# Output projection by token tiles from a split w_out kept on chip, with each tile's routing between later matmuls

## What was changed

The output projection takes tokens tile by tile. Both halves of w_out are split once into resident buffers (`wo`, 64 KB of each partition); tiles 0 and 1 go together while the splits are made, then tile 2 and tile 3. Between their matmuls TensorE transposes the rows of h of earlier tiles, makes their logits, the counts of earlier tokens and their part of the row table. Transposes take h before its norm: the gain is folded into the router's weights, the row's factor is applied to the logits, and the expert rows get their gain when they are moved out of PSUM after the gather, now by VectorE instead of ScalarE. Logits come with the tokens on the partitions, so that the transposed copy and the folding matmuls go. The normed rows are made one tile at a time by ScalarE in a single buffer `hn2`, each after the last one's store has landed. The SBUF places of the slots move: experts 0 to 2 are loaded when they were, then expert 3, w1 and w3 of expert 4 and w2 of expert 5 after the last matmul of the projection, the rest after the routing. The gather now waits itself for the last store of the normed rows.

```diff
+RT = 2 * NE + EXPERTS - NE
...
-    mgT = [sb(f"mgT_{n}", [P, KD, SEQ], 124 + 16 * h, F32R) for h, n in enumerate(("hi", "lo"))]
+    mgT = sb("mgT", [P, NT, 2, KD, P], 127.75, F32R)
+    wo_at = ((11, 66), (111.75, 50))
+    wo = [[sb(f"wo{c}{n}", [P, KD, 512], wo_at[c][h], F32R) for h, n in enumerate(("hi", "lo"))] for c in range(2)]
...
+    h2T = [sb(f"h2T{b}", [P, KD, P], 127.75 + 4 * b) for b in range(2)]
+    hn2 = sb("hn2", [P, D], 135.75)
...
-    wslot_at = (159.75, 183.75, 87.75, 111.75, 135.75, 63.75)
-    w13 = [sb(f"w13_{s}", [P, 2, 2, 4 * F], at) for s, at in enumerate(wslot_at)]
-    w2s = [sb(f"w2s_{s}", [P, 2, D], at + 16) for s, at in enumerate(wslot_at)]
+    w13_at = (159.75, 183.75, 87.75, 111.75, 63.75, 127.75)
+    w2s_at = (175.75, 199.75, 103.75, 151.75, 79.75, 143.75)
+    w13 = [sb(f"w13_{s}", [P, 2, 2, 4 * F], at) for s, at in enumerate(w13_at)]
+    w2s = [sb(f"w2s_{s}", [P, 2, D], at) for s, at in enumerate(w2s_at)]
...
+    OUT0 = 4 * NT
+    OUT_ORDER = ((0, 0), (1, 0), (0, 1), (1, 1), (2, 0), (2, 1), (3, 0), (3, 1))
+    OUT_BANK = ((0, 1), (2, 3), (0, 1), (2, 3))
+    LOGIT_BANK = (6, 6, 0, 1)
...
+                    (gain_r[:, :], norm_ffn_g[0].rearrange("(k p) -> p k", p=P)),
+                    (gain_x[:, :, :], norm_ffn_g[0].rearrange("(h p c) -> p c h", h=2, c=4)),
...
-            sp.dma_start(gain_ffn[:, :], norm_ffn_g.to_broadcast([P, D])).then_inc(ld_gf, 16)
...
-            sp.wait_ge(acc_done, 6 * NT)
-            for s in range(3, RING - 1):
-                load_expert(s, s)
...
-            load_up(RING - 1, RING - 1)
+            sp.wait_ge(acc_done, OUT0 + 2 * NT)
+            load_expert(3, 3)
+            load_up(4, 4)
+            load_down(5, 5)
             sp.wait_ge(weights_in, 1)
...
-            load_down(RING - 1, RING - 1)
+            sp.wait_ge(st_hn2, 16 * NT)
+            load_up(5, 5)
+            sp.wait_ge(kept_ok, 1)
+            load_down(4, 4)
...
+            def wout_high(c, kp):
+                act.activation(wo[c][0][:, 2 * kp:2 * kp + 2, :], land_e[c][:, 2 * kp:2 * kp + 2, :],
+                               ACT.Copy).then_inc(wout_hi, 1)
...
+            def half_squares(n, sums):
+                i, c = OUT_ORDER[n]
+                act.wait_ge(h2_ok, n + 1)
+                ins = act.activation(ps[6 if i == NT - 1 else 7][:, :], h2[:, i, 512 * c:512 * (c + 1)], ACT.Square,
+                                     accum_out=ss2[:, c, i:i + 1])
+                if sums:
+                    ins.then_inc(sq_sum, 1)
+                else:
+                    link(ins)
+            def turned_rows(i, half):
+                act.wait_ge(t2_done, 2 * i + half + 1)
+                if i >= 2:
+                    act.wait_ge(lg_done, i - 1)
+                act.activation(h2T[i % 2][:, 4 * half:4 * half + 4, :].rearrange("p k t -> p (k t)"),
+                               ps[(4, 2)[i == 1] + half][:, :], ACT.Copy).then_inc(t2_ev, 1)
+            def factors(g):
+                act.wait_ge(var_ok, 6 + g)
+                cols = (slice(0, 2), slice(2, 3), slice(3, 4))[g]
+                estimate(rstd[:, cols], nw1[:, cols])
+            def normed_rows(i, g):
+                act.wait_ge(rstd_ok, 2 + g)
+                if i:
+                    act.wait_ge(st_hn2, 16 * i)
+                act.activation(hn2[:, :], h2[:, i, :], ACT.Copy, scale=rstd[:, i:i + 1]).then_inc(rt_ok, 1)
+                act.wait_ge(rt_ok, i + 1)
+                act.dma_start(hn2_rows[2 * P * i:2 * P * (i + 1), :].rearrange("(p h) d -> p (h d)", h=2),
+                              hn2[:, :]).then_inc(st_hn2, 16)
+            for n in range(4):
+                half_squares(n, n == 3)
+            for half in range(2):
+                turned_rows(0, half)
+            factors(0)
+            for half in range(2):
+                turned_rows(1, half)
+            normed_rows(0, 0)
+            normed_rows(1, 0)
+            for n in (4, 5):
+                half_squares(n, n == 5)
+            for half in range(2):
+                turned_rows(2, half)
+            factors(1)
+            normed_rows(2, 1)
+            half_squares(6, False)
+            turned_rows(3, 0)
+            half_squares(7, True)
+            turned_rows(3, 1)
+            factors(2)
+            normed_rows(3, 2)
+            for s in range(ROWS):
+                last = act.activation(xg[s][:, :], cst[:, 0:512], ACT.Copy, scale=0.0)
+            last.then_inc(zeroed, 1)
             load_table(ACT.Exp)
             act.wait_ge(exp_in, 1)
...
+            act.activation(gex[:, :, :], gex[:, :, :], ACT.Exp)
             act.activation(p2[:, :], p2[:, :], ACT.Exp).then_inc(exp_out, 1)
             load_table(ACT.Sigmoid)
...
+            act.wait_ge(tab_done, 2)
+            act.activation(vals_kept[:, :, :, :].rearrange("p a v e -> p (a v e)"),
+                           vals[:, :, :, :].bitcast(F32).rearrange("p a v e -> p (a v e)"), ACT.Copy).then_inc(kept_ok, 1)
...
+            def wout_low(c, kp):
+                dve.wait_ge(wout_hi, 4 * c + kp + 1)
+                at = (slice(None), slice(2 * kp, 2 * kp + 2), slice(None))
+                tt(wo[c][1][at], land_e[c][at], wo[c][0][at].bitcast(F32), ALU.subtract).then_inc(wout_lo, 1)
...
-                tt(mgT[1][:, c, :], mg[c % 2][:, :], mgT[0][:, c, :].bitcast(F32), ALU.subtract).then_inc(mg_lo, 1)
...
+            def residual(n):
+                i, c = OUT_ORDER[n]
+                dve.wait_ge(acc_done, OUT0 + n + 1)
+                half = h2[:, i, 512 * c:512 * (c + 1)]
+                tt(half, half, ps[OUT_BANK[i][c]][:, :], ALU.add).then_inc(h2_ok, 1)
...
-                    stt(hn2[:, i, cols], h2[:, i, cols], rstd[:, i:i + 1], gain_ffn[:, cols],
...
+                tt(mgT[:, :, 1, c, :], mg[c % 2][:, :].rearrange("p (i t) -> p i t", i=NT),
...
+            def choose(i0, i1):
+                tiles, n = range(i0, i1), i1 - i0
+                at = slice(i0, i1)
+                dve.wait_ge(lg_done, i1)
+                for i in tiles:
+                    last = stt(lg[:, i, :], ps[LOGIT_BANK[i]][:, RT * i:RT * (i + 1)], rstd[:, i:i + 1], bias_rt[:, :], ALU.mult, ALU.add)
+                link(last)
+                top8(topg, lg, tiles)
...
+                              bc(cst[:, c0 + 2 * i0:c0 + 2 * i1].unsqueeze(2), [P, 2 * n, EXPERTS]), ALU.mult)
+                link(last)
+            def ranks(i0, i1, g):
+                dve.wait_ge(before_done, g + 1)
+                for i in range(i0, i1):
+                    before = ps[LOGIT_BANK[i]][:, RT * NT + EXPERTS * i:RT * NT + EXPERTS * (i + 1)]
+                    last = tt(pickc[:, 2 * i:2 * i + 2, :], pick[:, 2 * i:2 * i + 2, :],
+                              bc(before.unsqueeze(1), [P, 2, EXPERTS]), ALU.mult)
+                link(last)
+                ik = slice(2 * i0, 2 * i1)
+                link(dve.reduce_sum(rank[:, ik], pickc[:, ik, :], axis=AX.X))
+                tt(rank1[:, ik, :], bc(cst[:, C_SLOT:C_SLOT + P].unsqueeze(1), [P, 2 * (i1 - i0), P]),
+                   bc(rank[:, ik].unsqueeze(2), [P, 2 * (i1 - i0), P]), ALU.is_equal).then_inc(tab_in, 1)
+            for c in range(2):
+                for kp in range(1 - c, 4):
+                    wout_low(c, kp)
+            dve.wait_ge(ld_h2, 16 * NT)
+            for n in range(4):
+                residual(n)
             norm_factors(0)
...
+            choose(0, 2)
+            residual(4)
+            residual(5)
             norm_factors(1)
...
+            ranks(0, 2, 0)
+            choose(2, 3)
+            residual(6)
+            ranks(2, 3, 1)
+            residual(7)
+            norm_factors(2)
+            choose(3, 4)
+            ranks(3, 4, 2)
...
+            def x_ev(e, b):
+                dve.wait_ge(t_done, e + 1)
+                tt(xT[b][:, :].rearrange("p (c h t) -> p c h t", c=4, h=2), ps[b][:, :].rearrange("p (c h t) -> p c h t", c=4, h=2),
+                   bc(gain_x[:, :, :].unsqueeze(3), [P, 4, 2, CAP]), ALU.mult).then_inc(t_ev, 1)
...
-            accumulate(N_MOV_B, (mgT, 0), 4, ready=lambda k: pe.wait_ge(mg_lo, k + 1))
-            accumulate(N_MOV_B + 4, (mgT, 0), 0)
...
+            def out_step(i, c, k):
+                return split_mm(ps[OUT_BANK[i][c]][:, :], [mgT[:, i, h, k, :] for h in range(2)],
+                                [wo[c][h][:, k, :] for h in range(2)], k == 0, k == KD - 1)
+            for c in range(2):
+                for kp in range(4):
+                    pe.wait_ge(wout_lo, 4 * c + kp + 1)
+                    steps = [(k2, i) for k2 in range(2) for i in range(2)]
+                    for k2, i in steps if kp < 3 else sorted(steps, key=lambda step: step[1]):
+                        k = 2 * kp + k2
+                        if c == 0 and i == 0:
+                            pe.wait_ge(mg_lo, k + 1)
+                        last = out_step(i, c, k)
+                        if k == KD - 1:
```

(150 more changed lines are left out.)

206 lines of the change are left out of this document (67 added, 139 removed).

## What the kernel has to compute

```python
merged = gates[:, :, 0] * y_attn + gates[:, :, 1] * y_pool
h = h + merged @ w_out[l]
hn = rmsnorm(h, norm_ffn_g[l]).reshape(B * L, D_MODEL)
y_ffn = hierarchical_moe(hn, w_group[l], b_group[l], w_router[l], b_router[l], w1[l], w3[l], w2[l])
h = h + y_ffn.reshape(B, L, D_MODEL)

def hierarchical_moe(x2, ...):
    g_prob = softmax(x2 @ w_group + b_group);  g_top, g_idx = top_k(g_prob, 1)
    e_logits = x2 @ w_router + b_router                       # 4 groups x 8 experts
    e_top, e_idx = top_k(softmax(e_logits of group g_idx), 2)
    e_w = e_top / sum(e_top) * g_top
    for each expert e: y += (silu(x2 @ w1[e]) * (x2 @ w3[e]) * e_w[e]) @ w2[e]
```

## Baseline

| | |
|---|---|
| device time, median of 3 | 671.71 us (671.49 to 672.34) |
| the profiled execution's own time | 670.95 us |
| its span | 669.1 us |
| mean granted clock of TensorE | 0.966 |
| TensorE matmul busy (PE) | 602.8 us (90%) |
| VectorE / ScalarE / GpSimd busy | 264.5 / 211.2 / 91.6 us |
| HBM read / written | 147.56 MB / 16.27 MB |

### Profiler output for the unedited kernel

One profiled execution on the slowest core, in us unless ns is written; L12 is line 12 of the kernel. 1 busy time (PEld: TensorE's weight loads), 2 busy tenths in 40 slices (PEclk: granted clock), 3 DMA queues, 4 the chain that ended last, 5 costly groups with the idle time before them and its releaser, 6 DMA issues.

```text
span 669.1 us, 9481 instructions
## 1 busy us (share of the span) xinstructions
PE 602.8 (90%) x3448; PEld 409.2 (61%) x3448; DVE 264.5 (40%) x579; ACT 211.2 (32%) x387; POOL 91.6 (14%) x145
## 2 busy tenths in 40 slices
PE   2699999999999999999999975999999988877885
PEld 1685888876767676778888653555545544444442
DVE  3733433266666656667733562111111111111116
ACT  5531432404444444364422550222212221111110
POOL 3100000000000000000000003233333432222200
PEclk9999999999999999989999985999989998889998
DMA  7792640012422155122379495999999999999956
GB/s 253 201 259 73 211 177 0 1 46 36 84 57 95 63 95 188 63 63 63 113 300 410 146 407 195 372 407 407 406 408 408 406 406 409 407 408 406 401 226 262
DMA packets 61661, 156.19 MB, mean 233 GB/s; under 512 B 10804, under 2 KB 23604, under 8 KB 61632
## 3 DMA queue, kind: packets, MB, share of 16 engines
q1 hardware_dynamic: 56096, 145.49, 59.4%
q0 software_dynamic: 4960, 8.23, 3.3%
q10 hardware_dynamic: 576, 2.10, 0.8%
HBM read 147.56 MB, written 16.27 MB: 245 GB/s over the span
## 4 chain that ended last, share of the span: by engine, by line
PE 64%; DMA 19%; DVE 5%; SPq 5%; issue 4%; ACT 3%; POOL 1%; POOLq 0%; DVEq 0%; ACTq 0%
PE ps L1371 39%; DMA w<-in_w 10%; DMA xg<-hn_rows,ixg 7%; PE ps L1657 5%; PE ps L1687 4%; SPq L495 4%; PE ps L1544 3%; PE ps L1472 2%; PE ps L1488 2%; PE ps L1640 2%; DMA xin<-in_x 1%; PE ps L1427 1%; ACT probs L791 1%; PE ps L1718 1%; PE ps L1455 1%
## 5 line engine op out<-in xcount | busy, mean ns | idle before, releaser
L1657 PE MATMUL ps<-w,xT 128*64 128x256 f32 x1024 | 126.7, 398 | 20.7 <-DMA w<-in_w 19.2
L1657 PEld LDWEIGHTS ps<-w,xT 128*64 128x64 f32 x1024 | 77.5, 143 | 76.5 <-issue 38.4
L1303 DVE SCALAR_TENSOR_TENSOR hh<-ps,gcol,ex 128x128 f32<-128x128 f32 x32 | 11.2, 351 | 143.7 <-ACT ex L921 143.7
L1687 PE MATMUL ps<-w2s,hhT 128*64 128x512 f32 x240 | 60.9, 630 | 0.0
L917 ACT ACTIVATE xT<-ps 128x512 f32<-128x512 f32 x32 | 19.1, 597 | 116.5 <-PE ps L1640 116.5
L617 POOL DMA_INDIRECT xg<-hn_rows,ixg x32 | 33.7, 1053 | 25.4 <-POOL ixg L614 25.4
L630 POOL DMA_INDIRECT y_rows<-ye,ixs x30 | 30.9, 1029 | 25.2 <-POOL ixs L627 23.1
L1306 DVE COPY hhT<-ps 128x128 f32<-128x128 f32 x32 | 9.3, 292 | 60.8 <-PE ps L1677 59.6
L1640 PE MATMUL ps<-cst,xg 128*128 128x128 f32 x128 | 23.5, 309 | 9.0 <-DMA xg<-hn_rows,ixg 8.8
L932 ACT ACTIVATE ye<-ps 128x512 f32<-128x512 f32 x30 | 17.9, 597 | 41.9 <-PE ps L1687 41.9
L791 ACT ACTIVATE probs<-sc,nmx 128x144 f32<-128x144 f32 (+3 forms) x32 | 18.1, 568 | 36.0 <-DVE nmx L1086 36.0
(11 more groups left out here) (293 smaller groups left out, 1168.9 us busy)
## 6 DMA issues: line engine op xcount, KB each, us to landing
w<-in_w SPq DMA_DIRECT2D x128, 512.0 KB, 15.6
w2s<-in_w SPq DMA_DIRECT2D x32, 1024.0 KB, 18.2
land_b<-in_w_in SPq DMA_DIRECT2D x4, 2048.0 KB, 18.8
land_s<-in_w_in SPq DMA_DIRECT2D x8, 1024.0 KB, 10.4
y_rows<-zero_rows SPq DMA_DIRECT2D x8, 512.0 KB, 6.7
land_e<-in_w_out SPq DMA_DIRECT2D x2, 2048.0 KB, 8.9
yfin<-y_rows SPq DMA_DIRECT2D x8, 512.0 KB, 7.5
nfb<-nf_rows SPq DMA_DIRECT2D x4, 528.0 KB, 4.4
```

The costliest lines, as they stand in the source:

```text
L1657: last = mm(ps[2 + b][CAP * fh:CAP * (fh + 1), 0:2 * P].rearrange("p (w f) -> p w f", w=2), held, w13[s][:, :, h, k:k + P], start=c == 0 a ...
L1687: last = mm(ps[6 + b][CAP * dh:CAP * (dh + 1), :], hhT[b][:, CAP * j:CAP * (j + 1)], w2s[s][:, j, 512 * dh:512 * (dh + 1)], start=j == 0, ...
```

## A guess before measuring

Bounds: TensorE to 376.2 us, 27.3 us of routing, then expert weights at some 407 GB/s. Terms +8 - 3.9 - 10.2 + (1 to 4) gave -5 to -2 us, taken as -3.5: 668.2 us, range 663 to 673.

## On the chip

Slower: a run takes 0.75% more time than it did.

| | before | after |
|---|---|---|
| device time, median, us | 672.37 | 678.93 |
| ratio to before, 95% interval | | 1.0075 (1.005 to 1.0101) |
| profiled execution's own time, us | 670.95 | 677.9 |
| its span, us | 669.1 | 676.1 |
| TensorE matmul busy, us | 602.8 | 602.8 |

The change made the kernel slower by 0.75%, 5 us by the ratio, 6.6 us between the medians and 7.0 us between the two profiled executions. The prediction had been 668.2 us. One of the eight executions of the changed kernel took 1490.44 us; the ratio leaves it out, and without it the median is 678.88 us.

What follows compares the result with a forecast made beforehand.

Steps and rivals of the forecast that it cites:

- The projection would end near 384.5 to 386 us: Output projection on TensorE: about 6 us of transposes and logits plus 2 us of small matmuls added, no wait counted.
- Logits at 1.00 us a tile: Router logits on TensorE among the projection matmuls, priced at 1.00 us for each of three tiles.
- The tail from the projection to the first gather: Routing of one tile: 10 us to its row table, as much or more to its store's landing; gather near 399.5 us.
- The weight stream pays 8 us: Expert weights: +8 us for the later request, -3.9 us earlier hn2 stores, -10.2 us idle time, 1 to 4 us left standing.
- the 4 us by which the gather was forecast earlier: First gather after the routing: forecast to start near 399.5 us instead of 403.46 us.
- The strongest way to the other side: Between tiles: VectorE's chain or ScalarE's store waits hold TensorE 6 us or more, about 675 us; slower had chance 0.15.
- The moved copy (ScalarE to VectorE) is hidden: Expert stage: the copy moved to VectorE, about 0.6 us an expert, was claimed to be hidden under the weights.

## Review

### Why the prediction was wrong

The main cause of the measured +0.75% is TensorE's time in the output projection. From the first projection matmul to the last it grew from 43.7 to 60.1 us, 16.4 us, while the tail from there to the first gather shrank only by 11.2 us. Of the 16.4 us, 6.65 us go with two waits of TensorE for VectorE (2.3 and 2.6 us) and the lower clock behind one of them (1.8 us): with both taken away the stage took 53.5 us and the kernel 669.98 us, ratio to before 0.9965 (0.9944 to 0.9986), instead of 1.0075 (1.005 to 1.0101). So without the waits the change is a gain of 0.35%, and the waits turn it into a loss.

Point by point:

- *The projection would end near 384.5 to 386 us.* This step failed: it ended at 394.9 us. The sum had put 8 us of transposes, logits and small matmuls into the stage and no wait. The extra work was 9.8 us (53.5 - 43.7, measured without the waits), so that term was 1.8 us too small, and the merge ended 1.0 us later. The waits, put at nothing, were the larger error, 6.65 us. TensorE stood still for 2.3 us at the second step of w_out: only two token tiles share a step in the new order, so a step of matmuls covers 2.7 us instead of 5.4 us, but its split (1.05 us on ScalarE, 1.24 us on VectorE) still began after the last merge. And it stood still for 2.6 us before the transposes of tile 3, since VectorE took the ranks of tiles 0 and 1 (1.4 us) and the choice of tile 2's experts (3.3 us) ahead of the residual that they needed. With the residuals moved ahead the kernel took 674.14 us, ratio 1.0038, instead of 678.93 us, ratio 1.0075; with the second step split early it took 674.48 us, ratio 1.0028.
- *A wait has a second price.* In the stretch behind the 2.6 us wait the granted clock was 0.69, that is, in part at the lower of its two levels (1.2 and 2.4 GHz), after 1.00 in the 26 us before it. The 12 matmuls there took 3.67 us where 12 at full clock take 2.76 us (twice the 1.38 us of six), and the eight small ones ahead of them 1.81 us instead of the 0.81 us they took with both waits gone. Behind the other wait the clock differed between executions: five kernels have the same wait of 2.3 us near 340 us, and from 340 to 360 us the granted clock was 1.00 in two of their traces, the changed kernel's among them, and 0.91 in the other three. In one of these three, whose code up to there is the changed kernel's (w2 of expert 5 asked for early), the projection took 61.7 us instead of 60.1 us. In both kernels without that wait the clock was 1.00. This may be why splitting the second step early saved more time than its 2.3 us; no run shows that. The stretches of the changed kernel (window, us, busy of PE, PEld, DVE, ACT, POOL, PEclk, DMA share, GB/s):

```profile
360.60:386.80 26.20, 26.20 (x154) 22.57 (x152) 9.96 (x53) 8.45 (x17) 0.00 (x0) 1.00 0.45 181
386.80:389.40 2.60, 0.05 (x1) 0.00 (x0) 2.33 (x12) 0.00 (x0) 0.00 (x0) 1.00 0.01 3
389.40:394.90 5.50, 5.47 (x23) 4.75 (x23) 0.00 (x0) 1.32 (x3) 0.00 (x0) 0.69 0.00 0
```

- *Logits at 1.00 us a tile, from the row of the kernel before.* Mis-sized: they took 1.71 us, 2.1 us more for three tiles. The row was of another shape. Before, w_rt with its 36 columns was the stationary operand and 128 tokens moved; after, h2T with 128 columns is stationary and 40 columns move. The trace has 16 weight loads of 128 columns a tile and a pace of 0.107 us for each pair of load and matmul. The Trainium skill, page "TensorE: Matmul & The Clock Gate", section "LDWEIGHTS (loading the stationary operand)", puts a load at its columns divided by 1.2 in ns, so 107 ns for 128 columns; 16 of them are an estimate of 1.71 us. The trace agrees, with 1.71 us. The kernel before also wrote its steps in turn to output partitions from 0 and from 64, so that two could be under way at once. No run separates this from the shape, but it is likely to be part of the 1.00 us: twelve float32 matmuls of 512 moving columns, two records each, took 10.38 us at full clock in one of the variants, which makes an estimate of 0.108 us for a record of 128 columns, and there each took 0.0625 us.
- *The tail from the projection to the first gather would be about 14.5 us, 10 us for the row table and as much or more for the landing of the last normed rows.* The total was right, 14.75 us, and so was what sets it: GpSimd's wait ended with that store. The terms were not. The store was issued 5.5 us behind the projection, not some 7 us, landed after 8.0 us, not 9.3 us, and the gather started 1.3 us behind the landing; 7 and 9.3 us would have made 16.3 us, so errors cancelled here. The table of rows took 12.2 us and not 10 us. It was ready 1.3 us before the store landed, so the store's own price is no more than that. With both waits gone the gather waited for that store too.
- *The weight stream pays 8 us for the later request of experts 3 to 5 and gets back idle time.* The sum charged the request and credited the idle time as two terms, though the one was absorbed by the other; the request alone changed nothing that the runs show. With 1 MB of that load moved 18 us ahead the kernel took 678.55 us, ratio 1.0089, no gain; with the request 12.6 us earlier and the first slot free at the same time (424.41 against 424.66 us) the span was 675.0 against 676.1 us, where 12 us of gain would be expected had the request set the end. In all eight profiled executions the end lay 250.6 to 252.6 us behind the first release of a slot, while the request for expert 3 ranged from 377.6 to 397.9 us. The forecast of 3.5 us less from this sum came near the 4 us by which the gather was forecast earlier, so it was not this term that put the result outside the range. The room is small, though. Before, the DMA rate stood at 29 GB/s or less from 410 us to 418 us, up to the first transfers that the release let start. In the changed kernel it was 305 to 422 GB/s from 396 to 423 us and low only from 423 to 426 us (127, 4 and 78 GB/s), and with both waits gone it was never under 200 GB/s from 390 to 429 us. So the 17.4 us by which the request came later used up nearly all the idle time ahead of the release; whether the end would still follow a release that comes earlier than 416.6 us, no run shows.
- *The strongest way to the other side: VectorE's chain, or ScalarE's wait for each store, holds TensorE up by 6 us or more between the tiles, with 675 us.* VectorE's part is what happened, in two places and with 6.65 us, of which 4.9 us are standing still. ScalarE did wait 6.0 us for a store, at 371 us, but TensorE never waited for it inside the projection. Slower had been given a chance of 0.15. The order of VectorE's calls in the diff showed the second place: the residual of tile 3 stood behind ranks and a choice that last 4.7 us together, with 4 steps of matmuls, 2.7 us, to cover them.
- *The moved copy (ScalarE to VectorE) is hidden.* Nothing speaks against it: from the first slot's release to the end both kernels took the same within 0.5 us, although the copy took 0.69 us instead of 0.60 us, once an expert.

What stays open: whether interleaving is better than the same work in one block. With all routing behind the last matmul the kernel took 674.93 us, ratio 1.0027 (1.0007 to 1.0048), against 1.0038 (1.0016 to 1.006) for the interleaved order with the same one wait left; these can't be told apart. The 1.0 us by which the merge ended later is not put down to the change: that event lay between 337.1 and 340.7 us in the five kernels with the same code ahead of it (the changed one and four of its variants).

### What to carry to other kernels

Work put between the matmuls of a full engine is paid for in full there and must take more off the tail than it adds; here, without waits, 9.8 us stood against 11.9 us (a tail of 14.0 us instead of 25.9 us), so one wait was enough to lose it all: with either of the two left the kernel was slower than before, by 0.38% and 0.28%. When a loop is cut into smaller pieces, compare the length of each piece of matmuls with the chain on the other engines that the next piece needs, in the order in which those engines take their calls, and put the result that TensorE waits for first. Before pricing a load that is asked for later, look whether its queue is idle ahead of the event that really opens the stream, and how much of that idle time the later request uses up.

### What was not expected of the hardware

- A 40-column matmul with 128 stationary columns costs as much as its weight load: 0.107 us for each of 16, against 0.0625 us with 36 stationary and 128 moving columns, written in turn to two halves of the output partitions; how much of the difference is the shape and how much the two halves, no run shows.
- Matmuls meant to keep the clock up held back the real ones. In plain float32 with 512 columns they took 0.86 us each at full clock (12 in 10.38 us), and three of them 4.1 to 5.5 us at a lower one, longer than the choice of experts for one tile (3.3 us); in the changed kernel VectorE stood idle for 1.4 us ahead of the last ranks, since the matmuls that these need stood behind the three on TensorE. Fewer were better even so: with all routing behind the last projection matmul, 3 instead of 12 of them brought the ratio from 1.0131 (1.0084 to 1.0178) to 1.0027 (1.0007 to 1.0048).
- The same wait of TensorE was not always followed by a lower clock: of five traces with a wait of 2.3 us at the same place, three show a granted clock of 0.91 from 340 to 360 us, right behind it, and two show 1.00.
